# Convolution of the first token half inside attention, memory K/V in the first stage: a hybrid decoder layer on eight cores

### Which function is being tuned?

```python
h = rms_norm(x, norm_mix)
q, kc, vc, ksl, vsl, kw, vw, g, u = split(h @ w_in)
o_nsa = gated sum of compressed, selected and window attention
# convolution group: 1024 channels, 31 taps
a, b = jnp.split(u, 2, axis=-1)
c = depthwise_causal_conv(a * jax.nn.sigmoid(b), conv_w) + conv_b
o_conv = jax.nn.silu(layer_norm(c, ln_g, ln_b))        # over the 1024 channels
x = x + jnp.concatenate([o_nsa, o_conv], axis=-1) @ w_out
# memory: K and V of 256 tokens that depend on nothing above
hm = rms_norm(mem, norm_mem_kv)
k, v = rms_norm(hm @ w_mk, mk_norm), hm @ w_mv
x = x + softmax_attention(rms_norm(rms_norm(x, norm_mem_q) @ w_mq, mq_norm), k, v) @ w_mo
x = x + (jax.nn.silu(h2 @ w_gate) * (h2 @ w_up)) @ w_down   # h2 = rms_norm(x, norm_ffn)
```

### What does the change do?

The first half of the convolution and its layer norm become part of the generator that fills attention, up to the SiLU, which waits for attention's end. The tap blocks are made on the host and come as two weight blocks (`cg0`, `cg1`) through the ring. Sums of the first half are added up on GpSimd and reduced by two f32 matmuls. The second half keeps sums by matmuls and runs alone after attention, the SiLU of the first half beside it; its layer norm runs beside the output projection. The result of the convolution takes the place of its input `hglu`. Memory norm and K/V go among the K/V projections of the first stage, with a weight buffer of their own.

```diff
-BLOCK_ORDER += ["mk0", "mk1", "mv0", "mv1"] + [f"wo{i}" for i in range(8)] + ...
+BLOCK_ORDER += ["cg0", "cg1"] + [f"wo{i}" for i in range(8)] + ...
# first stage
+def mem_block(j):
+    for half in range(2):
+        if j < 2:
+            psi = proj_fm(wmk, wmkb, half, hmT, [hmTb], 0, 256)
+            pnorm(psi, 256, ..., kmnT[:, h, :], kmnTb[h])
+        else:
+            psi = proj_tm(wmk, wmkb, hmT, [hmTb], half * 128, 256)
+            copy_op(evac_engine(), vmaug[...], src, ...)
+    if j < 3:
+        mem_load(j + 1)
+mem_at = {(1, 3): 0, (1, 5): 1, (2, 1): 2, (2, 3): 3}
 for q_ in range(4):
     for k_, kind in enumerate(kvblocks):
         kv_block(q_, kind, k_, lambda step: next_norm(q_, k_, step))
+        if (q_, k_) in mem_at:
+            mem_block(mem_at[q_, k_])
# end of u_proj, the generator that fills attention
-    for k in range(NH4):
-        h4_load(k)
-    for k in range(2):
-        build_dg(k)
+    for _ in range(2):
+        cg.append(wget() + (self.wcur - 1,))
+    conv_tiles(0)
+    h4_tiles(3)
+    h4_more(8)
+    yield from conv_half(0)
+    yield from conv_norm(0, (6, 7))
+def settle(ready_=(), vac=()):
+    while need(ready_, vac) > PE.clk:
+        yield need(ready_, vac)
+def conv_half(tc):
+    for ch in range(8):
+        h4_more(16)
+        yield from settle([dgb, hb], [bankb[b]])
+        for st in range(8):
+            for g in range(4):
+                matmul(bank[b][32 * g:32 * g + 32, :], lhsT=dg[:, 32 * (ch % 4) + 8 * g + st, :], rhs=hj[:, g, 4 * st:4 * st + 512], ...)
+            yield True
+        h4_free.append(h4_at.pop(k))
+        h4_more(16)
+        if tc and ch:
+            stats(ch - 1, 1 - j)          # two matmuls with ones
+        ACT: cv[:, ch, :] = Identity(0.5 * bank[b] + cb)
+        ACT: square = Square(0.5 * bank[b] + cb)
+        if tc:
+            DVE: copy of cv in bf16 for stats
+            continue
+        POOL: acc[:, 0, :] += cv[:, ch, :]
+        POOL: acc[:, 1, :] += square
+def conv_norm(tc, sb_):
+    ...                                   # tc 0: two f32 matmuls with ones32
+    for ch in range(8):
+        DVE: cv[:, ch, :] -= mean
+        DVE: cv[:, ch, :] *= rs
+        yield from settle([cvb_[ch]])
+    while AT.blocks:                      # attention not closed
+        yield 1e18
+    for ch in range(8):
+        ACT: catB[:, ch, tc * 512:(tc + 1) * 512] = Silu(cv[:, ch, :])
# attention
-if t > PE.clk and next(filler, self) is not self:
-    continue
+if t > PE.clk:
+    f_ = next(filler, 1e18)
+    if f_ is True:
+        continue
+    if f_ < t:
+        PE.clk = f_
+        continue
# after attention
-for k in range(8):
-    conv_group(k)
-    ...                                   # memory norm among the groups
-ln_prep()
-for k in range(8, 16):
-    conv_group(k)
-    ln_chunk(0, k - 8)
-xr_load(0)
-ln_prep()
-...                                       # memory K/V, 4 blocks
-ln_step(8)
-xr_load(1)
+xr_tile(0)
+h4_tiles(4)
+h4_more(16)
+conv_tiles(1)
+xr_load(0)
+both(conv_half(1), side)                  # side: what is left of the filler
+rest(side)
+fill = conv_norm(1, (4, 5))
 for cb in range(8):
-    drain(w_out_block(cb, wt, wb, 0, rot_proj))
+    both(w_out_block(cb, wt, wb, 0, rot_proj), fill)
+rest(fill)
+xr_tile(1)
+xr_load(1)
```

More of the change, by code:

```diff
@@ L28 @@
 PV_QN, PV_KNC, PV_KNS, PV_KNW, PV_MQN, PV_MKN = 64, 65, 66, 67, 68, 69
-PV_CB, PV_LNG, PV_LNB, PV_CW = 70, 78, 86, 94
-PV_GB = 94 + 256
+PV_CB, PV_LNG, PV_LNB = 70, 78, 86
+PV_GB = 94
 PV_POSK = PV_GB + 24
@@ L33 @@
 NPV = PV_POSV + 32
-CB_CS, CB_WS, CB_TRI, CB_CM, CB_OV, CB_ID, CB_ONE, CB_ID4 = 0, 128, 256, 384, 1408, 1441, 1569, 1697
-NCB = 1729
+CB_CS, CB_WS, CB_TRI, CB_CM, CB_OV, CB_ID, CB_ONE = 0, 128, 256, 384, 1408, 1441, 1569
+NCB = 1697
 CHUNK = [256] + [512] * 7
@@ L49 @@
     BLOCK_ORDER += [f"ua{_i}", f"ub{_i}"]
-BLOCK_ORDER += ["mk0", "mk1", "mv0", "mv1"] + [f"wo{i}" for i in range(8)] + ["mq0", "mq1", "wo1", "wo0", "mq0", "mq1", "mo0", "mo1"]
+BLOCK_ORDER += ["cg0", "cg1"] + [f"wo{i}" for i in range(8)] + ["mq0", "mq1", "wo1", "wo0", "mq0", "mq1", "mo0", "mo1"]
 BLOCK_ORDER += ["gt0"]
@@ L97, in _cost @@
     if name == "pe":
-        return max(n, 64) / 2.4
+        quad = n == 512 and list(i.outs[0].ap)[0][1] == 32
+        return max(n, 64) / (8.0 if quad else 2.4)
     if name == "act":
@@ L366, in build @@
         pvb = self.buf("pvec")
[L367 removed]
+        cid = self.tile(G, "cid", [128, 256], BF16)
         cidb = self.buf("cid")
@@ L370, in build @@
         epsb = self.buf("eps")
+        ones32 = self.tile(G, "ones32", [128, 128], F32)
+        ones32b = self.buf("ones32")
+        MK = self.scope()
+        kmnT = self.tile(MK, "kmnT", [128, 4, 256], BF16, hi=True)
+        kmnTb = [self.buf(f"kmnT{h}") for h in range(4)]
+        vmaug = self.tile(MK, "vmaug", [128, 2, 4, NV], BF16, hi=True)
+        vmaugb = self.buf("vmaug")
         NX = 4
@@ L376, in xload @@
         def xload(gt):
-            return dma(SP, xt[gt % NX][:, :], self.xc[gt * 128:(gt + 1) * 128, :], w=[xtb[gt % NX]])
+            i = gt - 2 if gt > 9 else gt
+            src = self.memb[(gt - 8) * 128:(gt - 7) * 128, :] if gt in (8, 9) else self.xc[i * 128:(i + 1) * 128, :]
+            return dma(SP, xt[gt % NX][:, :], src, w=[xtb[gt % NX]])
         xtok = [xload(0)]
-        dma(SP, cid[:, :], self.cbf_d[:, CB_ID:CB_ID + 288], w=[cidb])
+        dma(SP, cid[:, :], self.cbf_d[:, CB_ID:CB_ID + 256], w=[cidb])
         xtok += [xload(1)]
@@ L556, in build @@
         xs0b = [self.buf(f"xs{j}") for j in range(3)]
+        hmT = self.tile(S0, "hmT", [128, 16, 256], BF16)
+        hmTb = self.buf("hmT")
         ss0 = [self.tile(S0, f"ss{j}", [128, 4], F32) for j in range(NX)]
@@ L570, in norm_b @@
         def norm_b(gt):
-            q_, i_ = gt // 4, gt % 4
+            if gt in (8, 9):
+                norm_tile_b(PV_NMKV, hmT, 128 * (gt - 8), hmTb, xs0[gt % 3], xs0b[gt % 3])
+                return
+            q_, i_ = (gt - 2 * (gt > 9)) // 4, (gt - 2 * (gt > 9)) % 4
             norm_tile_b(PV_NMIX, hT, 32 + (q_ % 2) * 512 + i_ * 128, hTb[q_ % 2], xs0[gt % 3], xs0b[gt % 3], tail=htailb if gt == 7 else None)
@@ L623, in build, with mem_load @@
         early = {("vc", 3): [(norm_a, 4)], ("ksl", 1): [(norm_b, 4), (norm_a, 5)], ("ksl", 3): [(norm_b, 5), (norm_a, 6)], ("vsl", 2): [(norm_b, 6), (norm_a, 7)], ("vsl", 3): [(norm_b, 7), (norm_a, 8)]}
+        wmk = self.tile(S0, "wmk", [128, 16, 256], BF16)
+        wmkb = self.buf("wmk")
+        def mem_load(j):
+            dma(POOL, wmk[:, :, :], self.wblk_d[BLOCK_AT[MEM_BLOCKS[j]], :, :].rearrange("p (k n) -> p k n", k=16), w=[wmkb])
+        def mem_block(j):
+            for half in range(2):
+                if j < 2:
+                    h = j * 2 + half
+                    psi = proj_fm(wmk, wmkb, half, hmT, [hmTb], 0, 256)
+                    pnorm(psi, 256, pvec[:, PV_MKN:PV_MKN + 1], [pvb], kmnT[:, h, :], kmnTb[h])
+                else:
+                    psi = proj_tm(wmk, wmkb, hmT, [hmTb], half * 128, 256)
+                    src = bank[psi][:, 0:256].rearrange("p (g d) -> p g d", g=2)
+                    copy_op(evac_engine(), vmaug[:, half, j * 2 - 4:j * 2 - 2, 0:128], src, r=[bankb[psi]], pw=[vmaugb])
+            if j < 3:
+                mem_load(j + 1)
+        mem_at = {(1, 3): 0, (1, 5): 1, (2, 1): 2, (2, 3): 3}
         def next_norm(q_, k_, step):
-            gt = (q_ + 1) * 4 + k_
+            gt = 8 + k_ if q_ == 1 else 14 + k_
             if q_ == 0:
@@ L629, in next_norm @@
                     fn(t)
-            elif step == 1 and q_ < 3 and k_ < 4:
+            elif step == 1 and k_ < (0, 6, 4, 0)[q_]:
                 norm_b(gt)
-                if gt + 1 < 16:
+                if gt + 1 < 18:
                     norm_a(gt + 1)
@@ L690, in build, with ready, vacant, need @@
         hseg = [[htailb, hTb[0]], hTb, [hTb[1]]]
+        def ready(bufs):
+            return max([0.0] + [_seen(t, PE) for b in bufs for t in b.w.values()])
+        def vacant(bufs):
+            return max([0.0] + [_seen(t, PE) for b in bufs for t in list(b.w.values()) + list(b.r.values())])
+        def need(ready_=(), vac=()):
+            return max(ready(ready_), vacant(vac))
+        cg = []
         def u_proj():
@@ L709, in u_proj @@
                 wrel()
+                if j4 == 1:
+                    h4_tiles(1)
+                    h4_more(1)
             P1.close()
[L711 to L716, removed]
-            for k in range(NH4):
-                h4_load(k)
@@ new lines, in build, with h4_tiles, h4_more @@
+        h4_free, h4_at, h4_next = [], {}, [0]
+        def h4_tiles(n):
+            for _ in range(n):
+                j = len(h4_free) + len(h4_at)
+                t_ = self.tile(HG, f"h4_{j}", [128, 4, 544], BF16)
+                h4_free.append((t_, self.buf(f"h4_{j}")))
+        def h4_more(limit):
+            while h4_free and h4_next[0] < limit:
+                k = h4_next[0]
```

(187 more changed lines are left out.)

35 lines of the change are left out of this document (12 added, 23 removed).

### Where does the old version spend its time?

How to read it: one execution, slowest core, us unless ns; L and a number is a source line. 1 busy time by engine, 2 the same in 40 slices (tenths; PEclk the granted TensorE clock), 3 DMA queues, 4 the chain that set the end, 5 groups by cost and what they waited for, 6 DMA issues and landing times.

```text
span 1797.8 us, 29978 instructions; the slowest of 8 cores (1790.3 to 1797.8 us)
## 1 busy us (share of the span) xinstructions
PE 1658.3 (92%) x10542; PEld 906.4 (50%) x10542; DVE 1040.2 (58%) x1966; ACT 560.0 (31%) x961; POOL 101.9 (6%) x150
## 2 busy tenths in 40 slices
PE   5899998999997768998789899999999999999998
PEld 2466545766664326866344344444444444444443
DVE  3543113666665454243645667777676776767776
ACT  2433244878777544123534010101001010010100
POOL 0000000000001230000000000000000000000000
PEclk9999998999999888999989999999999999999999
DMA  9910944423318329437414362644526454363514
GB/s 215 261 58 1 140 71 78 74 60 49 67 20 181 97 63 207 122 71 118 71 24 73 68 118 52 113 82 83 93 48 118 73 92 78 63 110 69 104 24 187
DMA packets 40400, 166.16 MB, mean 92 GB/s; under 512 B 6208, under 2 KB 22208, under 8 KB 22336
## 3 DMA queue, kind: packets, MB, share of 16 engines
q0 software_dynamic: 17616, 111.32, 36.4%
q1 hardware_dynamic: 22640, 52.93, 10.1%
HBM read 258.18 MB, written 8.52 MB: 148 GB/s over the span
## 4 chain that ended last, share of the span: by engine, by line
PE 84%; ACT 4%; DVE 4%; DMA 4%; issue 2%; DVEq 0%; SPq 0%; ACTq 0%; POOL 0%; POOLq 0%
PE pair L1494 15%; PE bank L1494 12%; PE bank L1546 9%; PE pair L1546 8%; PE bank L524 4%; PE pair L524 4%; PE pair L853 4%; PE bank L1249 4%; PE bank L832 3%; PE bank L701 3%; PE bank L706 3%; DMA arena<-wblk 2%; PE pair L1302 2%; DMA arena<-xc 2%; PE pair L1249 1%
## 5 line engine op out<-in xcount | busy, mean ns | idle before, releaser
L1494 PE MATMUL pair<-arena 128*128 128x512 bf16 x1280 | 289.3, 379 | 0.0
L842 ACT ACTIVATE arena<-bank,arena 128x512 bf16<-128x512 f32 (+3 forms) x402 | 215.5, 576 | 67.5 <-PE pair L853 29.4
L1494 PE MATMUL bank<-arena 128*128 128x512 bf16 x960 | 220.2, 379 | 0.0
L1494 PEld LDWEIGHTS pair<-arena 128*128 128x128 bf16 x1280 | 125.2, 98 | 151.0
L1513 ACT COPY arena<-pair 128x512 f32<-128x512 f32 x40 | 23.5, 587 | 515.4 <-PE pair L1494 503.9
L1546 PE MATMUL bank<-arena 128*128 128x512 bf16 x704 | 168.1, 382 | 6.9 <-DVE arena L1549 5.6
L1546 PE MATMUL pair<-arena 128*128 128x512 bf16 x704 | 166.8, 380 | 0.0
L1494 PEld LDWEIGHTS bank<-arena 128*128 128x128 bf16 x960 | 93.9, 98 | 113.3
L1549 DVE TENSOR_TENSOR arena<-bank,arena 128x512 f32<-128x512 f32 x176 | 121.6, 691 | 31.6 <-PE bank L1546 31.6
L1549 DVE TENSOR_TENSOR arena<-pair,arena 128x512 f32<-128x512 f32 x176 | 121.6, 691 | 30.4 <-PE pair L1546 30.4
L832 PE MATMUL bank<-arena 128*128 128x512 bf16 (+1 forms) x368 | 123.4, 342 | 12.9 <-ACT arena L842 12.2
(11 more groups left out here) (194 smaller groups left out, 2020.5 us busy)
## 6 DMA issues: line engine op xcount, KB each, us to landing
arena<-wblk POOLq DMA_DIRECT2D x106, 1024.0 KB, 10.4
arena<-xc SPq DMA_DIRECT2D x24, 1024.0 KB, 13.4
arena<-arena SPq DMA_DIRECT2D x64, 135.0 KB, 6.6
y<-arena SPq DMA_DIRECT2D x8, 1024.0 KB, 3.9
arena<-sel SPq DMA_DIRECT2D x28, 256.0 KB, 6.5
arena<-memb SPq DMA_DIRECT2D x2, 1024.0 KB, 7.6
arena<-cbf SPq DMA_DIRECT2D x1, 360.2 KB, 24.5
arena<-pvec SPq DMA_DIRECT2D x1, 219.0 KB, 10.3
```

What stands on the lines that cost most here:

```text
L842: op(ACT, lambda: nc.scalar.activation(out=Pt[pj][:, c:e], in_=bank[si][:, c:e], func=AF.Exp, bias=biasT[:, bc:bc + 1]), r=[bankb[si], bia ...
L1494: op(PE, lambda: nc.tensor.matmul(bank[bi][:, :], lhsT=lhs[:, k, :], rhs=rhs[:, k, :], start=(fresh and k == 0), stop=(k == 7), skip_group ...
```

### How fast was the old version?

| | |
|---|---|
| time, median of 3 runs | 1796.95 us (1795.83 to 1798.02) |
| profiled execution, its own time | 1798.82 us |
| its span on the slowest core | 1797.8 us |
| spans of the eight cores | 1790.3 to 1797.8 us |
| mean granted TensorE clock | 0.973 to 0.978 |
| busy in the span: TensorE, VectorE, ScalarE, GpSimd | 92%, 58%, 31%, 6% |
| chain that ended last, share of TensorE | 84% |

### What happened to the run time?

New time over old: 0.9864, so faster.

The changed kernel takes 1772.14 us (median of 4 runs, 1769.39 to 1774.36) against 1796.39 us in the same session: a ratio of 0.9864, with an interval of 0.9846 to 0.9882. It gains 24 us where 45 were forecast. Every time and ratio in this document is of fast executions alone; in a slow one the cores of a die show a lower granted clock and the time is longer.

The account below looks back on a forecast made before the run. Around the change TensorE's badly filled order was taken to decide everything, the convolution waiting rather than matmul-limited. 97 - 25 - 19 - 8 = 45 us gained gave 1752 us, between 1736 and 1773 us.

Parts of the forecast that it names:

- The piece between attention and the output projection: 97 us before, 82 of convolution and 15 of memory K/V; forecast to leave 25 us for the second half.
- the waits that were named: In the old convolution: beyond its 31 us of matmul groups, waiting for GpSimd's tap blocks, layer-norm statistics and the memory norm.
- Memory K/V in the first stage: First stage, TensorE already nearly full: K/V paid in full at 15 us plus two norm tiles' transposes, about 19 us.
- Attention: End of attention takes the convolution's first half, 15 us of matmuls and some 10 us of ScalarE evictions; growth 8 us.
- the median of 6.6 us from issue to landing: Inside attention: shifted loads take 6.6 us to land, with the moved matmuls queued behind them on TensorE.
- the idle share: End of attention: TensorE idle for 17.7 of 60 us, ScalarE for 13.7, taken as room for the first half.
- The second half alone: After attention, taps ready: eight groups with statistics 19 us; last loads and the first half's SiLU make it 25 us.
- The way to the other side: TensorE waits in its queue: attention grows 41 us, the other half still takes 41 us, 1801 us; slower had chance 0.03.

### Why was the prediction right in its direction and short by 20 us?

What the change gains, and what of it was forecast, by stages:

**The piece between attention and the output projection.** It was to shrink from 97 to 25 us, because the old convolution (82 us) waited and was not limited by its matmuls. That was right: measured from attention's last matmul, it went from 99.1 to 32.0 us. This is the main cause of the 24 us gained. It does not need the move into attention: with the first half put back behind attention, and the rest of the change kept, the kernel took 1770.5 us against 1772.1 us of the change, and 1760.9 us when the second half's loads were also put ahead of the residual rows. In that last kernel both halves, each as a stage of its own, took 53.2 us from attention's last matmul to the output projection; before, it was 99.1 us with 15 us of memory K/V in them.

Of the waits that were named, tap blocks, statistics and the memory norm, TensorE's table of the kernel before (600 to 682 us) has the statistics:

```profile
PE pair L1173 <- ACT arena L1168: 27.0, 12, 4.4
```

These are waits for the squares on ScalarE. The longest, 4.43 us until 618.16 us, followed the memory norm on ScalarE and VectorE (611.06 to 616.95 us), as forecast. No wait on a tap block is in the table. GpSimd's work on them shows in another place: each square stood behind a VectorE cast, and these casts took 0.83 us on average in the convolution before and 0.43 us in the second half of the kernel after, where GpSimd computes nothing (rows in the last section). What each of the removed works was worth alone was not run.

**Memory K/V in the first stage.** It was priced at 19 us, since TensorE is busy there for 83.2 of 85 us. Attention starts 15.1 us later, and in the stage TensorE is now busy for 96.2 of 99 us, 13 us more. The mechanism was right and the size high by 4 us.

**Attention.** This is the step that failed. "I let attention grow by 8 us": it grew by 31.3 us, and these 23 us are more than the whole miss. The step had two errors.

The first is 15 us of waiting. The prediction named the danger, loads ahead of matmuls in TensorE's list, and then priced it with the median of 6.6 us from issue to landing. That median says nothing of when a load is issued. In the kernel after, the shifted loads of all groups but the first are requested only from 556.96 us on, behind eight mask loads, while the first group starts at 552.8 us; TensorE stood still for 14.9 us in two waits, and all of attention with it: the score matmul behind the waiting group started at 568.48 us, after the load had released that group at 567.50. By the Trainium skill, "TensorE: Matmul & The Clock Gate", section "The mechanism", matmuls start and end strictly in program order; the trace agrees. The load that ended the second wait took 17.9 us, against a median of 5.1 us for all shifted loads, with two weight loads of 1 MB requested by GpSimd at 566.6 us; a run without these two was not made. The Trainium skill's "DMA: Bandwidth & Descriptors", section "Issuing engines are not separate DMA queues", says that transfers of different engines interleave on the same 16 DMA engines, which this load fits. When the program's clock model was told to expect these loads up to 20 us after issue, the waits vanished, attention shortened by 14.6 us and the kernel took 1757.1 us. That is the cause of most of the miss, shown by taking it away. The row that would have told it was in the trace before: 28 shifted loads that started only at 543.93 us, after the last `u` matmul at 537.7, and kept the queue for 29.5 us.

The second is the idle share. TensorE's 17.7 idle us of 60 were counted as room for 15 us of matmuls. In the kernel without load waits, attention still took 317.5 us, against 294.3 us with the half behind it: the half cost 23.2 us inside, with the start of its layer norm, and 16.4 us outside, without it. While it fills, ScalarE gets through 61 exponentials in the 59 us from 553 to 612 us; without it, 71 in the 51 us from 553 to 604. The windows of exponentials alone (ScalarE busy, count; clock; DMA share; GB/s), with the half and no waits:

```profile
553.00:612.00 59.00, 35.20 (x61) 0.97 0.80 169
```

and with the half behind attention:

```profile
553.00:604.00 51.00, 43.45 (x71) 1.00 0.56 101
```

The idle time was the short wait of a chain, score, exponential, product, and matmuls put into it push the next score back. That this is why there was no room is argued from it and not shown. Two other parts are in the rows. While the half filled attention (553 to 612 us), GpSimd added up its sums, and VectorE's mask products of 128x512, a step of the same chain, took 594 ns on average, against 431 ns with the half behind attention (553 to 604 us). And going back and forth between the two kinds of matmul costs TensorE some 7 us, an estimate that the last section works out. No run took these parts one by one.

**The second half alone.** It was put at 25 us with the SiLU of the first half. From its first matmul to the output projection it took 28.4 us (648.2 to 676.6). Its groups were priced at 1.91 us each; the first two took 5.93 us together, and the third, behind a wait of 3.77 us for the first group's statistics, while ScalarE did the SiLU of the first half (650.24 to 655.99 us), took 3.60 us at a granted clock of 0.50 (658.4 to 662.0 us), the lower of the two levels.

**What was left out.** From the output projection's start to SwiGLU the kernel gained 8.4 us that the sum did not have. Before, TensorE waited 4.7 us in one piece near its start for an accumulation on VectorE (L1252); after, it is busy for all of the first 58 us (677 to 735 us). Where the rest of the 8.4 us comes from was not followed.

**What evened out.** The time fell within the stated range by 0.9 us. That was luck in part: the terms that erred in the change's favour, 4 us in the first stage and 7 us from the output projection on, hide 11 of the 28 us that attention and the piece behind it went over.

The way to the other side, 1801 us, needed attention to grow by 41 us and the second half to stay at 41 us. The first came three quarters true. The second did not: that half took 28.4 us.

### What carries over to other kernels?

Work that fills another stage on an engine with one list must be ready when its place in the list comes: ask of each of its loads when it can first be requested (whose memory it takes, what stands before it in the queue), not how long a load takes. Where a clock model orders the list, an estimate of a landing that is too early holds up the whole stage: here 15 us, which a later estimate gave back. And before counting idle time of the host stage as room, look at whether it lies in pieces of its own chain: here a half that took 16 us as a stage cost 23 us inside attention, with the start of its layer norm, and the plain order, with the queue put right, came within 4 us. Work for a quiet engine has to be looked at beside its neighbours too: GpSimd's tap blocks held nobody up by being late, but VectorE's casts beside them took up to 2.1 us instead of 0.43.

### What did the runs show of the hardware that was not expected?

Cutting the packed convolution into pieces is not free. In one row, a group of 32 matmuls, each on 128 x 32 of the array, takes 1.91 us at the full clock in the timelines of every kernel here, eight rounds of four. Inside attention the half runs in 36 pieces, 15 of one round and 15 of two. The timeline of TensorE in the run whose clock model was told the landing times:

```profile
575.23 0.39 PE L994 MATMUL pair<-arena 128*128 128x129 bf16 x4
575.55 0.40 PE L831 MATMUL bank<-arena 128*32 128x512 bf16 x4
575.88 0.39 PE L973 MATMUL bank<-arena 128*128 128x512 bf16 x1
...
580.39 0.61 PE L831 MATMUL bank<-arena 128*32 128x512 bf16 x8
580.94 0.39 PE L973 MATMUL bank<-arena 128*128 128x512 bf16 x1
```

From the start of a piece to that of the next score matmul 0.33 us pass with one round and 0.55 us with two, so a round adds 0.22 us and each piece has 0.11 us on top. The four score-value products ahead of it take 0.32 us to the piece's start, where eight in a row took 0.46 us in the chain of the kernel after, so 0.23 us for four. So each piece costs about 0.2 us by these rows, and 36 pieces 7 us, an estimate. "TensorEngine Tiling (Array Packing)", section "Key Properties", in the Trainium skill says that changing the tiling mode drains TensorE; these gaps fit it, and no run shows that they are it.

VectorE's operations took longer while GpSimd computed. The casts of the convolution before, and one of them with the tap block that was built in the same time:

```profile
L1167 DVE CAST arena<-arena 128x512 bf16<-128x512 f32 x16 | 13.3, 833 | 30.9 <-ACT arena L1165 21.2 <-PE pair L1158 3.3 <-PE bank L1158 3.3
...
624.52 1.91 POOL L736 TENSOR_TENSOR arena<-arena 128x1024 bf16<-128x1024 bf16 x1 [8.64 <-PE bank L1158]
625.33 1.39 DVE L1167 CAST arena<-arena 128x512 bf16<-128x512 f32 x1 [2.63 <-ACT arena L1165]
```

Those with no tap block beside them took 0.41 to 0.43 us, as at 616.88, 658.51 and 674.79 us. The same casts in the second half of the kernel after (648 to 677 us; busy us, mean ns):

```profile
L841 DVE CAST arena<-arena 128x512 bf16<-128x512 f32 x8 | 3.4, 427 | 23.8 <-ACT arena L838 10.5 <-PE pair L831 8.3 <-PE pair L820 4.9
```

At the end of attention before the change, one of four mask products took 4.9 us (the median is 0.42 us) beside two tap blocks:

```profile
552.28 6.25 DVE L846 TENSOR_TENSOR arena<-arena 128x512 bf16<-128x512 bf16 x4 [0.25 <-ACT arena L842]
...
553.78 3.79 POOL L736 TENSOR_TENSOR arena<-arena 128x1024 bf16<-128x1024 bf16 x2
```

TensorE waited 4.3 us for it, and 4.2 or 4.3 us on every other core; in the later kernels, whose tap blocks come from the host, no wait on a mask product is longer than 1.0 us. This mask product and six of the 16 casts began well before GpSimd's operation ended, and each of the seven ended 0.27 to 0.29 us after it. That GpSimd's work held them is read from these times; no run changed it alone.
